# Four residual buffers and one slab order in the second pass of a two-layer trunk

**Profiler page.** One profiled execution on the slowest core, in us unless ns is written; L12 is line 12 of the kernel. 1 busy time (PEld: TensorE's weight loads), 2 busy tenths in 40 slices (PEclk: granted clock), 3 DMA queues, 4 the chain that ended last, 5 costly groups with the idle time before them and its releaser, 6 DMA issues.

```text
span 2048.3 us, 36935 instructions; the slowest of 8 cores (2033.6 to 2048.3 us)
## 1 busy us (share of the span) xinstructions
PE 1931.5 (94%) x14532; PEld 1043.2 (51%) x14532; DVE 1257.0 (61%) x2725; ACT 1225.5 (60%) x2333; POOL 168.2 (8%) x416
## 2 busy tenths in 40 slices
PE   4889999998999999999989999999899999999996
PEld 2345565654556554444434455555455555545453
DVE  4666656467665635666557756564766655277878
ACT  2557585854758576655634475666545657576564
POOL 5000000000000000001120000000000000000000
PEclk9999999999999999999999999999999999999998
DMA  9532212122221373597632211111111208345523
GB/s 180 137 92 70 68 49 78 32 78 63 73 62 33 77 207 130 137 214 200 174 118 71 70 35 58 55 53 37 63 60 55 50 14 212 104 147 182 154 84 118
DMA packets 84790, 199.43 MB, mean 97 GB/s; under 512 B 9750, under 2 KB 26890, under 8 KB 82058
## 3 DMA queue, kind: packets, MB, share of 16 engines
q1 hardware_dynamic: 75050, 167.19, 26.0%
q0 software_dynamic: 9568, 29.89, 8.7%
HBM read 172.27 MB, written 52.03 MB: 110 GB/s over the span
## 4 chain that ended last, share of the span: by engine, by line
PE 77%; DVE 9%; ACT 6%; DMA 5%; issue 2%; POOL 1%; POOLq 0%; DVEq 0%; SPq 0%
PE psa L101 75%; ACT sb_pt L108 3%; DMA sb_ona<-x 2%; ACT sb_sc L108 1%; DVE sb_pt L112 1%; DMA rows<-sb_rwo 1%; PE psa L104 1%; DVE sb_sg L120 1%; DVE sb_sc L112 1%; DVE sb_hb L120 1%; DMA sb_rb<-rows 1%; DMA sb_ckt<-rows 1%; DVE sb_mx L120 1%; ACT sb_sq L108 1%; DVE sb_qa L123 1%
## 5 line engine op out<-in xcount | busy, mean ns | idle before, releaser
L108 ACT ACTIVATE sb_pt<-psa 128x512 bf16<-128x512 f32 (+3 forms) x1248 | 606.4, 556 | 80.5 <-PE psa L101 72.8
L101 PE MATMUL psa<-sb_hb,sb_w 128*128 128x512 bf16 x2560 | 613.4, 382 | 21.1 <-DVE sb_sg L120 10.5
L101 PEld LDWEIGHTS psa<-sb_hb,sb_w 128*128 128x128 bf16 x2560 | 241.0, 98 | 296.4 <-DVE sb_sg L120 18.9
L101 PE MATMUL psa<-sb_qb,sb_ckt 128*128 128x512 bf16 (+3 forms) x1280 | 334.7, 348 | 11.7 <-ACT sb_pt L108 4.6
L112 DVE TENSOR_TENSOR sb_pt<-sb_pt,sb_eb 128x256 bf16<-128x256 bf16 (+2 forms) x608 | 176.0, 296 | 158.1 <-ACT sb_pt L108 147.0
L101 PE MATMUL psa<-sb_ckvt,sb_pt 128*128 128x129 bf16 x2176 | 224.2, 220 | 6.3 <-POOL sb_pt L129 5.3
L101 PEld LDWEIGHTS psa<-sb_ckvt,sb_pt 128*128 128x128 bf16 x2176 | 168.5, 98 | 99.9 <-POOL sb_pt L129 8.9
L101 PE MATMUL psa<-sb_qa,sb_ka 128*128 128x256 bf16 (+3 forms) x896 | 211.6, 300 | 8.2 <-ACT sb_pt L108 4.3
L101 PE MATMUL psa<-sb_w,sb_hb 128*128 128x512 bf16 x896 | 208.4, 379 | 2.2 <-DVE sb_w L112 1.1
L101 PEld LDWEIGHTS psa<-sb_va,sb_pt 128*128 128x128 bf16 x2240 | 134.3, 98 | 98.4 <-DVE sb_pt L112 28.4
L101 PE MATMUL psa<-sb_va,sb_pt 128*128 128x65 bf16 x2240 | 166.6, 194 | 10.5 <-DVE sb_ona L112 7.1
(11 more groups left out here) (162 smaller groups left out, 2605.5 us busy)
## 6 DMA issues: line engine op xcount, KB each, us to landing
sb_xs<-x SPq DMA_DIRECT2D x72, 256.0 KB, 3.8
mixd<-sb_mx SPq DMA_DIRECT2D x128, 128.0 KB, 1.9
sb_xs<-h SPq DMA_DIRECT2D x56, 256.0 KB, 3.7
sb_w<-w_in POOLq DMA_DIRECT2D x24, 512.0 KB, 17.4
sb_rb<-rows SPq DMA_DIRECT2D x38, 256.0 KB, 4.0
sb_w<-h SPq DMA_DIRECT2D x16, 512.0 KB, 11.1
y<-sb_w SPq DMA_DIRECT2D x16, 512.0 KB, 3.2
sb_cs<-ropes SPq DMA_DIRECT2D x30, 256.0 KB
```

Source lines behind the costliest of these rows:

```text
L101: return self.place(lambda h: h.matmul(out, lhsT=lhsT, rhs=rhs, start=start, stop=stop, skip_group_check=skip))
L108: return self.place(lambda h: h.activation(out=out, in_=in_, func=func, scale=scale))
```

**Old kernel.**

| | before |
|---|---|
| three executions | 2374.01, 2049.71, 2049.36 us |
| profiled execution | 2049.84 us, span of the slowest core 2048.3 us |
| spans of the eight cores | 2033.6 to 2048.3 us |
| mean granted clock of TensorE | 0.988 to 0.992 |
| PE busy | 1931.5 us, 94% |
| DVE, ACT, POOL busy | 61%, 60%, 8% |
| the chain that ended last | PE 77%, DVE 9%, ACT 6%, DMA 5% |

**Task.**

```python
for i in range(DEPTH):                                   # DEPTH = 2, D_MODEL = 1024, SEQ = 2048
    z = rmsnorm(h, norm_mix[i]) @ w_in[i]                # (B, S, 3008)
    q_a, k_a, v_a, gate_a, c_q, c_kv, k_rope_raw, gate_b = split_cols(z, IN_SIZES)
    o_a = chunked_relpos_attention(...)                  # 8 heads, own chunk of 64 and 8 before
    o_b = mla_attention(...)                             # 4 heads, low-rank q and kv, block-causal
    mixed = concatenate([o_a * silu(gate_a), o_b * silu(gate_b)])
    h = h + mixed @ w_out[i]                             # "out"
    gate = sigmoid(rmsnorm(h, norm_ple[i]) @ w_pg[i] + b_pg[i])   # "gate"
    h = h + (p[i] @ w_pe[i]) * gate                      # "emit"
return rmsnorm(h, norm_final)
```

**Modification.** Layer 0's second pass gets the four h buffers and the order of blocks of layer 1: G0, O2, G1, O3, G2, ... O7, G6, G7, in place of G0, O2, G1, O3, G2, G3, O4, O5, G4, G5, O6, O7, G6, G7. The residual of slab n+4 is asked for ten chunks after the chunk of slab n whose buffer it takes (five before, for slab n+2). The input weights of layer 1, which lie in the space of buffers 2 and 3, are loaded later. In both layers the eight casts of slab 0 (hcast, on ACT) stand behind the "out" products of slab 1, not of slab 0. In the projections the order of the first tiles is another: gate tiles (T_GB) alternate with the latent ones.

```diff
+W1_LATE = (16, 18, 20, 22, None, None, 4, 6, 0, 2, 8, 10, 12, 14)
...
-    one += z(T_CQ) + z(T_CQ + 1) + z(T_CKV) + z(T_GB)
-    one += [(0.3, 0.0, [("lsum", l, n)])] + z(T_GB + 1) + [(0.15, 0.2, [("lrow", l, n)] + ...)]
-    one += z(T_GB + 2) + z(T_GB + 3)
-    one += absorb if start else z(T_KR)
...
+    elif n > 0:
+        one += z(T_CQ) + z(T_CQ + 1) + z(T_GB) + z(T_CKV) + z(T_GB + 1) + sums + z(T_KR) + row + z(T_GB + 2) + z(T_GB + 3)
+    else:
+        one += z(T_CQ) + z(T_CQ + 1) + z(T_GB) + z(T_CKV) + va[0] + z(T_GB + 1) + sums + z(T_KR) + row + z(T_GB + 2) + va[1] + z(T_GB + 3)
...
-    if l == 0:
-        order = [(g, n, c) for g, n in ((1, 0), (0, 2), (1, 1), (0, 3), (1, 2), (1, 3)) for c in range(8)]
-        for n in range(4, NG, 2):
-            order += [(0, n + i, c) for i in range(2) for c in range(8)] + [(1, n + i, c) for i in range(2) for c in range(8)]
-    else:
+    order = [(1, 0, c) for c in range(8)]
+    for n in range(2, NG):
+        order += [(0, n, c) for c in range(8)] + [(1, n - 1, c) for c in range(8)]
+    order += [(1, NG - 1, c) for c in range(8)]
...
-        if l == 0 and 4 <= n + 2 < NG and c % 2 == 1:
-            put(i + 5, ("hload", l, n + 2, c // 2))
+        if l == 0 and n + 4 < NG and c % 2 == 1:
+            put(i + 10, ("hload", l, n + 4, c // 2))
...
+            if l == 0 and n == 5 and c == 7:            # behind O5
+                for k in range(6):
+                    put(i + 1 + 2 * k, ("w1", k))
-            if l == 0 and n == 1:                       # behind G1
-                for k in range(14):
-                    put(i + 3 + 5 * k, ("w1", k))
+            if l == 0 and n in (4, 5):                  # behind G4 and G5
+                for k in range(4):
+                    put(i + 6 + 2 * k, ("w1", 4 * n - 10 + k))
...
-        out0 = [(1.73, 1.0, [("out", l, 0, c), ("hcast", l, 0, c)]) for c in range(8)]
+        out0 = [(1.73, 1.0, [("out", l, 0, c)]) for c in range(8)]
...
+            more += [("hcast", l, 0, k) for k in ((2 * c - 4, 2 * c - 3) if 2 <= c < 6 else ())]
...
-        HBUF = [[2, 3, 0, 1, 0, 1, 0, 1], [2, 3, 0, 1, 2, 3, 0, 1]]
+        HBUF = [[2, 3, 0, 1, 2, 3, 0, 1]] * 2
```

More of the change, by code:

```diff
@@ L397, in project_steps @@
     one = absorb + [(0.0, 0.0, [("tables", l, 0)])] if l > 0 and n == 0 else []
-    one += z(T_CQ) + z(T_CQ + 1) + z(T_CKV) + z(T_GB)
-    one += [(0.3, 0.0, [("lsum", l, n)])] + z(T_GB + 1) + [(0.15, 0.2, [("lrow", l, n)] + ([("fills",)] if l == 0 and n == 0 else []))]
-    one += z(T_GB + 2) + z(T_GB + 3)
     start = l == 0 and n == 0
-    one += absorb if start else z(T_KR)
     lq = [[(0.43, 0.5 * (1 - hh % 2), [("lq", l, n, hh)])] for hh in range(4)]
@@ L410, in project_steps @@
     norm, tables = free(("lnorm", l, n)), free(("tables", l, n + 1)) if n < NG - 1 else []
+    sums, row = [(0.3, 0.0, [("lsum", l, n)])], [(0.15, 0.2, [("lrow", l, n)] + ([("fills",)] if start else []))]
+    if start:
+        one += z(T_CQ) + z(T_CQ + 1) + z(T_CKV) + z(T_GB) + sums + z(T_GB + 1) + row + z(T_GB + 2) + z(T_GB + 3) + absorb
+    elif n > 0:
+        one += z(T_CQ) + z(T_CQ + 1) + z(T_GB) + z(T_CKV) + z(T_GB + 1) + sums + z(T_KR) + row + z(T_GB + 2) + z(T_GB + 3)
+    else:
+        one += z(T_CQ) + z(T_CQ + 1) + z(T_GB) + z(T_CKV) + va[0] + z(T_GB + 1) + sums + z(T_KR) + row + z(T_GB + 2) + va[1] + z(T_GB + 3)
     if start:
@@ L414, in project_steps @@
     else:
-        two = va[0] + krt[0] + va[1] + krt[1] + norm + va[2] + va[3]
+        two = (va[0] + krt[0] + va[1] + krt[1] if n > 0 else krt[0] + krt[1]) + norm + va[2] + va[3]
         two += k[0] + ltr + k[1] + lq[0] + lq[1] + k[2] + lq[2] + lq[3] + k[3] + lr[0] + q[0] + q[1] + lr[1] + tables + q[2] + q[3]
@@ L466, in wide_steps @@
             put(i, ("out", l, n, c), ("hcast", l, n, c), ("gsq", l, n, c))
-            if c == 7 and (l, n) in ((0, 2), (0, 3), (0, 4), (0, 5), (1, 2), (1, 3)):
-                put(i + 1, ("mload", l, n + 2 if l == 0 else n + 4))
+            if c == 7 and n < 4:
+                put(i + 1, ("mload", l, n + 4))
+            if l == 0 and n == 5 and c == 7:
+                for k in range(6):
+                    put(i + 1 + 2 * k, ("w1", k))
             put(i + 2, ("gsum", l, n, c))
@@ L499, in wide_steps @@
                 put(i + 2, ("emb", l, n + 2))
-            if l == 0 and n == 1:
-                for k in range(14):
-                    put(i + 3 + 5 * k, ("w1", k))
-            if l == 1 and n < 2:
-                put(i + 1, ("mload", 1, n + 4))
+            if l == 0 and n in (4, 5):
+                for k in range(4):
+                    put(i + 6 + 2 * k, ("w1", 4 * n - 10 + k))
+            if n < 2:
+                put(i + 1, ("mload", l, n + 4))
             if l == 1:
@@ L1567, in input_weights @@
                         if b:
-                            po.wait_ge(*C.at("awide", "fsq", 0, b - 2, 7))
+                            po.wait_ge(*C.at("awide", "fsq", 0, b + 2, 7))
                             for k in range(4):
-                                po.wait_ge(*C.at(f"st{b}_{k}", 0, b - 2, 2 * k + 1))
+                                po.wait_ge(*C.at(f"st{b}_{k}", 0, b + 2, 2 * k + 1))
                         else:
-                            po.wait_ge(*C.at("pwide", "out", 0, 1, 7))
+                            po.wait_ge(*C.at("pwide", "out", 0, 5, 7))
                     po.dma(W1[:, a:a + 2, :], w_in_d[l, :, a:a + 2, :]).then_inc(*C.landed("w1_%d" % (a // 2), l))
@@ L1701, in pool_program @@
                     k = s[1]
-                    if k < 12:
-                        input_weights(1, W1_ORDER[k:k + 1])
-                    elif k == 12:
+                    if k < 4 or k >= 6:
+                        input_weights(1, W1_LATE[k:k + 1])
+                    elif k == 4:
                         latent_weights(1)
```

**After the run.** Run time went down by 1.2%.

The kernel took 2026.25 us (median of four executions, 2022.91 the fastest) against 2050.59 us for the kernel before in the same comparison: ratio 0.9875, 95% interval 0.9861 to 0.989, or 24 to 26 us less (23 to 28 by the interval). The forecast was 2036 us, 14 us less: the direction was right, the size was about half. Ratios compare only executions in the chip's faster state; in the slower one, which both kernels met (2168.48 us after, 2374.01 before), the cores of one die show a lower granted clock.

A forecast was written before the change was run, and what follows sets the result against it. TensorE, busy 94% of the span, was taken as the bound, so only its idle time and lost clock could be won. Terms 9 + 4.5 + 1 - 1 gave 13 to 14 us: 2036 us, 2025 to 2048 in 8 of 10 cases.

The forecast's parts named there:

- The casts: ScalarE's casts: moving them helps while exponentials press, and sums of squares come a little earlier; 1 us of 20.2.
- Stops for rows in the second pass: Layer 0's second pass: TensorE's two row stops go, 5.8 us, with lost clock 9 us; crowded weight loads cost 1 us.
- The lost clock: Around the first row stop: clock at 0.90 and 0.93 for 20 us each, about 3.4 us at full clock, won back.
- The queue standing at residual fetches: Layer 0's second pass: at the stops the transfer queue also waits for same-buffer stores; later fetches find them landed; no separate size.
- The projections: TensorE's 13.2 us of waits for gate-tile evictions: other tiles between give evictions time, 4 to 5 us won.
- The way to the other side: Crowded weight loads delay slab 7's row and layer 1's first values tiles, projection order blocks VectorE's masks; about 2056 us.

**Why the prediction fell short by ten microseconds.**

Direction right, size half: 14 us were forecast and 24 to 26 measured. The main cause of the measured gain is that eight casts of slab 0 no longer stand in ScalarE's in-order queue among the exponentials of the last slab's attention: moved alone, they made the kernel 0.5% faster (ratio 0.995, interval 0.9931 to 0.9969, that is 6 to 14 us), and in the whole change the stretch around them fell from 112.2 to 106.8 us in each of the two layers. The rest came in nearly equal shares from layer 0's second pass, with its block order, buffers and late loads (alone 0.9963, interval 5 to 10 us), and the projections' order (alone 0.9966, 4 to 9 us).

- **The casts: forecast 1 us, measured 10.8. This is the step that failed.** The forecast said that moving them helps ScalarE "while the exponentials press on it" and takes 1 us off TensorE's waits for sums of squares. It named the exponentials and put no price on them; it priced the wrong consumer. The 1 us itself can't be seen: those waits scatter from 17.2 to 23.1 us between the cores before, and from 13.9 to 28.2 with the casts alone moved. Before, each cast was queued right behind the product whose sum it needs, so ScalarE waited 1 to 2 us for TensorE to end that product and for VectorE's 0.7 us sum, 13.4 us at eight casts in each layer, while exponentials that were ready stood behind. With the casts left in the same stretch but each one product later, so that their input was there, 4.7 of the 5.4 us per layer came back. TensorE's own waits in the stretch went from 5.1 to 0.9 us, 4.2 of the 5.4 us. They were pieces of 0.3 to 1.1 us, nearly all in front of a product of scores, and most ended with an exponential; that such a product needs the exponential to free its bank of scores is read from the program. The other 1.2 us are not in the waits: TensorE's busy time for the same 879 products of the stretch went from 107.08 us to 105.92 when the casts alone were moved. Why it is longer with the pieces between stays open.
- **Stops for rows in the second pass: forecast 9 us less 1 us, measured 7 to 8. The size is right, the cause in part.** The forecast took both stops, 3.7 and 2.1 us, off by the O block of some 14 us between a row's start and its gate. With the buffers, fetches and weight loads of the change but the old order the kernel took what it took before (1.0005), so without the order there is no gain. But in that run the 3.7 us stop was gone without any O block: its row took 1.3 us in place of 8.2, with four buffers and with layer 1's weight loads no longer beside it. The other stop, where those loads now run, grew from 2.1 us to 7. The forecast had set 1 us for them; without the O block they would have cost the whole term, so that the size came out is partly luck. In the whole change that row still took 9.4 us; it is only hidden. The lost clock went with the stop, as forecast: 0.90 and 0.93 became 1.00.
- **The queue standing at residual fetches: wrong as a cause.** The forecast named it beside the short distance. Before, the two slow rows were issued 0.3 us after ScalarE had started to write them (870.26 and 870.53 us, 941.34 and 941.62) and then took 8.2 and 8.8 us to the read that waits for them; the queue did not delay their issue. With fetches five chunks behind in place of ten the second pass took as long as with the whole change, 237.3 against 237.2 us.
- **The projections: forecast 4.5 us, measured 7 by the ratio (0.9954 to 0.9979 is 4 to 9).** Waits for gate tiles fell from 13.2 us to 6.6 on the slowest core (6.6 or 6.7 on every core), so the mechanism was the right one; by this count the term was sized 2 us too low. The start of layer 1 gave 2.2 us of it.
- **The way to the other side did not come.** The forecast's way to a slower kernel was that crowded weight loads hold up the row of slab 7 and the start of layer 1. Layer 1's weight loads fill the transfer engines from 925 us on (1.04 in 934 to 954 us), but the row that they met was that of slab 5. The row of slab 7 took 3.0 us to its read, against 1.2 before, with no stop of TensorE, and the start of layer 1 was 2.2 us shorter.

The Trainium skill's page "Perfetto Trace Analysis" (Optimizing Scalar/DVE Operations) says of ScalarE and VectorE that when they aren't saturated but cause bubbles on other engines, "breaking up instructions may allow work to be completed sooner". The trace agrees with the diagnosis: ScalarE was 60% busy over the span, and yet 13.4 us of its standing still cost TensorE 5.4; here the cure was the order, and smaller pieces were not tried.

**What to carry to other kernels.**

Read the idle time that a profile shows before the instructions of the helper engines too: an engine at 60% that waits at the head of an in-order queue for something not yet due holds up all that is ready behind it. Place such a side job at least one producer's length behind its producer; here one product later gave 4.7 of 5.4 us, with the same work in the same stretch. And where a round trip through DRAM lies between two blocks, look at what runs beside it, as buffers and weight loads that were moved made one trip's write 1.3 us in place of 8.2 and another one's 10.0 in place of 8.8; an independent block between hid a write of 9.4 us here, though the transfer engines were full beside it.

**What the runs showed of the hardware.**

- A 2 KB write from SBUF to DRAM, timed to the read that waits for its landing, took 1.2 us (821.05 to 822.23 us, before, with the transfer engines at a share of 0.46 around it) and 10.0 us (932.08 to 942.08, old order with four buffers) where they were full (share 1.02): a factor of eight for the same transfer. The Trainium skill's page "DMA: Bandwidth & Descriptors" (Latency and other measured facts) has the access time of the memory alone go from 0.2 us on average to 2 us at high load. The trace agrees in the direction; the write as a whole grew by 8.8 us, more than that access. Whether it was the memory or packets of other transfers ahead on the same engines wasn't tried.
- A stop of TensorE of 7 us was followed by 20 us at a granted clock of 0.84, that is 3 us lost to the clock. The stop of 3.7 us before was followed by 20 us at 0.85 (887 to 907 us), again 3 us lost, and the stop of 2.1 us lost nothing (1.00 from 958 to 978 us). In these three the loss was not in proportion to the stop.
- Five chunks of distance less, on fetches that wait for the landing of a store in the queue of SyncE, changed nothing that the runs resolve, though that queue is in order. That what stood behind them had an O block's time to spare is the likely reason; it wasn't tested by itself.
